# Expert 0's rows by a selection product on TensorE, with plain normalised rows scattered and the affine moved to the turned tiles

## The chip, the cores and the metric

The kernel runs on one core of one Trainium2 chip. Its time is the device time of one execution in microseconds; the profile comes from one execution, whose own time is given beside its span. TensorE multiplies into PSUM, VectorE and ScalarE work on SBUF and PSUM, POOL (GpSimd) and SP (SyncE) here mostly issue DMAs. A TensorE instruction is a weight load and a matmul; an f32 matmul that is no transpose is recorded as two.

## The reference

Two layers over 512 tokens of width 1024, all in f32: windowed attention with a context prefix and a dense SwiGLU, then a short gated convolution and a top-2-of-8 expert SwiGLU. Every sub-layer has the same form, and the last one is where the change lies:

```
h = x * (1 + sc2) + sh2                       # per column, from the conditioning vector
logits = h @ w_router; top 2 of 8; gates = softmax of the two
y[token] = sum over its 2 experts of gate * (silu(h @ w1[e]) * (h @ w3[e])) @ w2[e]
x = layer_norm(alpha * x + g2 * y)
```

`x` itself is the output of the layer norm of the convolution. The kernel holds it as a plain normalised value n and folds two affine maps over columns: one gives h from n, the other gives alpha * x, the residual of the end.

## The kernel before

**Numbers.** A product of f32 values is taken as three matmuls of a high and a low part: high x high, high x low, low x high (lines 1998 to 2000). Every weight unit of 1 MB (128 x 2048 f32) and every token tile is therefore split: ScalarE copies the high part, VectorE subtracts it for the low part.

**Experts.** The 8 experts run one after the other; each has room for 256 rows in two tiles of 128 (`tiles`, 1 or 2 by the count of its tokens), or one tile and a narrow piece of 32 or 64 rows computed in another way. An expert is 7 groups, and a group has two up units of two weight loads each (w1 and w3, units 0 to 3) and two down units (4 and 5). SP loads units into six slots (`raw`), waiting for VectorE to have used the slot (`raw_used`) and, by a list that it reads after `routed`, for a piece to have been read. ScalarE's `high(j)` and VectorE's `low_part(j)` split unit j. TensorE runs `up_first` (24 matmuls in a one-tile expert), `down` of the group before, `up_second`, `down`, with `turn_hidden` between.

**Routing.** After the last layer norm's sums, TensorE turns the normalised columns `XZ` into rows (`rows(i)`, four token tiles), ScalarE applies mean and deviation on the way to SBUF (`XR`, line 1145), and VectorE finds the two experts of each token (lines 1714 to 1732). TensorE counts tokens per expert with matmuls of ones and a triangle (lines 2341 to 2346), and VectorE makes from it each token's place in its expert (`dest_ready`, line 1767), the lists for SP (`routed`, line 1798), the places to gather from and the gates (`back_ready`, line 1812). TensorE also spreads the affine's columns over all partitions (`spread`, line 2327) and VectorE forms h in rows (`HT`, lines 1738, 1739, 1748, 1769). POOL scatters `HT` to a DRAM table `xg_d`, one row a token and choice (line 855), waits for it and loads expert 0's 256 rows into `XG` (line 874). VectorE meanwhile applies the residual's affine to `XR` in place (the second use of `affine_tile`). `HT` lies in the space of the low parts of units 2 and 3, so VectorE waits for the scatter before `low_part(2)`.

**Token tiles.** TensorE turns `XG` into four PSUM banks of two 128-column slices (`token_tiles`, line 2364), ScalarE copies the high part (`XTH`) and a narrow copy for pieces (`XTF`, lines 1167 and 1168), VectorE subtracts the low part (`XTL`, line 1832), and `up_first` waits for each tile. At the end of an expert its last group does this for the next one: three tiles, then a weight unit's split, then the fourth tile and the result's copy. POOL loads the next expert's rows into `XG` when the four tiles are turned.

All order is written by hand with semaphores; each engine's program is a list of instructions in loops.

Of the kernel before, what the change touches and what calls it, by code (L numbers as in the profile page):

```python
# [25 lines left out]
P = 128  # L26
D = 1024
# [109 lines left out]
NO_KIND = 4  # L137


def program(nc, small, xT_in, ctxT_in, rope, maskin, rconst, lnrow, w_mod, w_pre, w_moe, out):  # L140
    with ExitStack() as ctx:
# [7 lines left out]
        def put(name, shape, dt, at=None):  # L149
# [83 lines left out]
        HT = put("ht", [P, 4, D], F32, o_al)  # L233
# [76 lines left out]
        ROW = put("g2_row", [1, D], F32, r2 + 68608)  # L310
# [4 lines left out]
        row_d = nc.dram_tensor("g2_row_kept", [1, D], F32).ap()  # L315
# [32 lines left out]
        wra_ready, wsum_ready, spread_full, ht_ready = map(sem, (  # L348
            "router_scaled", "router_sums", "affine_rows_full", "ht_ready"))
# [10 lines left out]
        row_ready, row_out, xr_ready, g2_in = map(sem, ("g2_row_ready", "g2_row_out", "residual_rows", "g2_in"))  # L360
# [60 lines left out]
        XT_ORDER = (0, 1, 3, 2)  # L421

# [12 lines left out]
        def arrived_rows(i, over):  # L435

            return (YS[:, 0, :], YS[:, 1, :]) if i == over == 0 else (YG[i][0][:], YG[i][1][:])

# [265 lines left out]
        def _(sp):  # L704
# [63 lines left out]
            sp.wait_ge(xg_in, 16)  # L768
# [9 lines left out]
            def last_rows(n):  # L778
                sp.dma_start(G2R[:], row_d[0:1, :].partition_broadcast(P)).then_inc(g2_in, 16)
# [3 lines left out]
            sp.wait_ge(row_out, 16)  # L783
            sp.wait_ge(xt_full, 4 * NE)
# [22 lines left out]
        def _(pool):  # L807
# [66 lines left out]
            pool.dma_start(XG[:], rows(xg_d, 0)).then_inc(xg_in, 16)  # L874
# [5 lines left out]
            with pool.Fori(0, NE - 1) as e:  # L880
                pool.wait_ge(xt_full, e * 4 + 4)
# [31 lines left out]
        def _(act):  # L913
# [229 lines left out]
            for i in range(4):  # L1143
                act.wait_ge(tr_full, i + 1)
                act.activation(XR[:, i, :].rearrange("p (b n) -> p b n", b=2), PS[:, 2 + 2 * (i % 2):4 + 2 * (i % 2), :],
                               ACT.Identity, bias=SHIFTS[:, i:i + 1], scale=RSTD[:, i:i + 1]).then_inc(tr_free, 1)
            act.wait_ge(gate_in, 1)
# [15 lines left out]
            def token_tiles(i):  # L1163
# [62 lines left out]
            turn_e["xt"] = 4  # L1226
            for j in (2, 3, 4):
                high(j)
            act.wait_ge(spread_full, 5)
            act.activation(ROW[:].rearrange("p (b n) -> p b n", b=2), PS[0:1, 2:4, :], ACT.Copy).then_inc(row_ready, 1)  # L1230
            act.wait_ge(row_ready, 1)
            act.dma_start(row_d, ROW[:]).then_inc(row_out, 16)
# [3 lines left out]
            act.wait_ge(row_out, 16)  # L1236
# [38 lines left out]
        def _(dve):  # L1275
# [458 lines left out]
            def affine_tile(dst, i, first, second):  # L1734

                src = XR[:, i, :].rearrange("p (b n) -> p b n", b=2)
                d = dst[:, i, :].rearrange("p (b n) -> p b n", b=2)
                step(dve.tensor_tensor(d, src, PS[:, first:first + 2, :], ALU.mult))
                return dve.tensor_tensor(d, d, PS[:, second:second + 2, :], ALU.add)

            def row_tile(i):
                dve.wait_ge(tr_free, i + 1)
                affine_tile(HT, i, 0, 6).then_inc(ht_ready, 1)

            first_row = HT[:, 0, :].rearrange("p (b n) -> p b n", b=2)
            dve.wait_ge(tr_free, 1)
            dve.wait_ge(spread_full, 1)
            dve.tensor_tensor(first_row, XR[:, 0, :].rearrange("p (b n) -> p b n", b=2), PS[:, 0:2, :], ALU.mult)
            dve.wait_ge(pos_full, 1)
            dve.tensor_copy(POS_L[:], PS[:, 2, 0:4 * NE].rearrange("p (b e) -> p b e", b=NBLK)[:, :, NE - 1])  # L1750
# [17 lines left out]
            dve.wait_ge(spread_full, 2)  # L1768
            dve.tensor_tensor(first_row, first_row, PS[:, 6:8, :], ALU.add).then_inc(ht_ready, 1)
            for i in range(1, 4):  # L1770
                row_tile(i)
# [41 lines left out]
            dve.wait_ge(spread_full, 4)  # L1813
            for i in range(4):
                ins = affine_tile(XR, i, 0, 6)
            ins.then_inc(xr_ready, 1)
# [11 lines left out]
            def token_tiles(i):  # L1828
# [3 lines left out]
                dve.tensor_tensor(XTL[:, 2 * q:2 * q + 2, :].rearrange("p k n -> p (k n)"), PS[:, q, :],  # L1832
                                  XTH[:, 2 * q:2 * q + 2, :].rearrange("p k n -> p (k n)").bitcast(F32),
# [85 lines left out]
            dve.sem_inc(ys_b, 1)  # L1919
            for i in range(4):  # L1920
                token_tiles(i)
            dve.wait_ge(scattered, 16 * 8)
            low_part(2)
            low_part(3)
# [758 lines left out]
```

## Time and profile before

| what | value |
|---|---|
| median of 3 runs | 2208.92 us (2208.74 to 2209.15) |
| the profiled execution's own time | 2208.28 us |
| its span | 2206.7 us |
| TensorE busy | 2129.4 us, 96% |
| VectorE busy | 1529.2 us, 69% |
| ScalarE busy | 1138.8 us, 52% |
| DMA over the span | 516.40 MB, mean 234 GB/s |

A row of a timeline has the start, the length from the first start to the last end, engine, line, operation, output and inputs, and how many instructions are merged; in brackets stands how long the engine had been idle, and what released it. Instructions of one engine overlap a little, so the distance between starts is less than the length of one. Times count from the span's start. `SPq` is the queue that issues a DMA.

### The profile page before, as it was taken

What the parts mean: (1) busy time and instruction counts of PE and PEld (TensorE: products, weight loads), DVE (VectorE), ACT (ScalarE), POOL (GpSimd) and SP (SyncE); (2) the same over time, 40 slices, a digit from 0 to 9 for tenths busy, and PEclk for the clock granted to TensorE, in tenths of its full rate; (3) what the DMA queues carried; (4) which work ended last, traced back from release to release, by engine and by line L of the source; (5) the groups of instructions that cost most, each with busy time, mean ns of one, the idle gap of its engine ahead of it and who ended that gap; (6) DMA issues with size and microseconds to landing.
All of it is one profiled execution on the core that took longest, in us unless ns stands there. A gap on an engine that the chain in (4) does not pass through costs nothing.

```text
span 2206.7 us, 33590 instructions
## 1 busy us (share of the span) xinstructions
PE 2129.4 (96%) x12100; PEld 1701.9 (77%) x12101; DVE 1529.2 (69%) x1415; ACT 1138.8 (52%) x1290; POOL 375.4 (17%) x249
## 2 busy tenths in 40 slices
PE   6999999999999999789999999999999999999997
PEld 4866688888887988678777788888888887666785
DVE  3467766666577544689766644459999997555898
ACT  4136635222223522367655534348788876544685
POOL 0030005999991000100000000000000000000101
PEclk8999999999999999899999999999999999999998
DMA  8573023555443222499676755549999997555994
GB/s 325 205 282 129 1 99 115 191 186 199 162 177 133 77 94 77 154 356 371 264 277 267 301 196 189 197 174 401 372 382 371 381 380 291 233 215 207 378 378 170
DMA packets 78020, 516.40 MB, mean 234 GB/s; under 512 B 8961, under 2 KB 9089, under 8 KB 20866
## 3 DMA queue, kind: packets, MB, share of 16 engines
q1 hardware_dynamic: 61488, 442.98, 52.2%
q0 software_dynamic: 16464, 72.50, 8.8%
q8 instruction: 46, 0.75, 0.1%
q14 instruction: 20, 0.16, 0.0%
q10 hardware_dynamic: 2, 0.00, 0.0%
HBM read 482.94 MB, written 32.51 MB: 234 GB/s over the span
## 4 chain that ended last, share of the span: by engine, by line
PE 89%; DVE 6%; ACT 2%; issue 2%; DMA 1%; SPq 0%; DVEq 0%; ACTq 0%
PE ps L1998 26%; PE ps L2000 25%; PE ps L1999 25%; PE ps L2379 3%; PE ps L2455 2%; PE ps L2445 1%; PE ps L614 1%; PE ps L647 1%; PE ps L658 1%; DVE lo L1285 1%; PE ps L2057 1%; DVE fl L1589 1%; PE ps L2176 1%; DMA raw_pair<-w_mod 1%; DVE nrm L578 0%
## 5 line engine op out<-in xcount | busy, mean ns | idle before, releaser
L1998 PE MATMUL ps<-ah,hi 128*128 128x512 f32 (+1 forms) x768 | 285.6, 372 | 5.7 <-DVE al L1450 2.4
L1999 PE MATMUL ps<-al,hi 128*128 128x512 f32 (+1 forms) x768 | 283.8, 370 | 0.0
L2000 PE MATMUL ps<-ah,lo 128*128 128x512 f32 (+1 forms) x768 | 283.7, 369 | 0.0
L1533 DVE TENSOR_TENSOR lo<-raw,hi 128x2048 fp32r<-128x2048 f32 x112 | 255.8, 2284 | 0.0
L1533 DVE TENSOR_TENSOR lob<-raw_pair,hib 128x2048 fp32r<-128x2048 f32 x112 | 251.7, 2283 | 0.4 <-ACT hib L1030 0.4
L1533 DVE TENSOR_TENSOR loa<-raw_pair,hia 128x2048 fp32r<-128x2048 f32 x112 | 251.1, 2283 | 1.1 <-ACT hia L1030 1.1
L1285 DVE TENSOR_TENSOR lo<-raw_pair,hi 128x2048 fp32r<-128x2048 f32 x59 | 193.2, 3278 | 78.5 <-ACT hi L919 76.2
L1030 ACT ACTIVATE hia<-raw_pair 128x2048 fp32r<-128x2048 f32 x112 | 214.3, 1914 | 51.2 <-DMA raw_pair<-w_moe 51.1
L1030 ACT ACTIVATE hi<-raw 128x2048 fp32r<-128x2048 f32 x112 | 214.7, 1917 | 10.7 <-DMA raw<-w_moe 10.7
L1030 ACT ACTIVATE hib<-raw_pair 128x2048 fp32r<-128x2048 f32 x112 | 214.8, 1919 | 3.4 <-DMA raw_pair<-w_moe 3.4
L1998 PE MATMUL ps<-hia,xth 128*128 128x512 f32 x504 | 203.6, 404 | 2.1 <-issue 2.1
L1998 PE MATMUL ps<-hib,xth 128*128 128x512 f32 x504 | 202.4, 402 | 2.2 <-issue 2.2
L1998 PE MATMUL ps<-hi,hh 128*128 128x512 f32 x504 | 201.4, 400 | 2.9 <-DVE hl L1825 2.9
L1155 ACT ACTIVATE se<-ps 128x512 f32<-128x512 f32 x112 | 66.9, 598 | 257.4 <-PE ps L2000 257.4
L1999 PE MATMUL ps<-lob,xth 128*128 128x512 f32 x504 | 196.6, 390 | 1.0 <-issue 1.0
L1999 PE MATMUL ps<-lo,hh 128*128 128x512 f32 x504 | 197.4, 392 | 0.0
L2000 PE MATMUL ps<-hi,hl 128*128 128x512 f32 x504 | 197.2, 391 | 0.0
L2000 PE MATMUL ps<-hia,xtl 128*128 128x512 f32 x504 | 197.1, 391 | 0.0
L2000 PE MATMUL ps<-hib,xtl 128*128 128x512 f32 x504 | 196.9, 391 | 0.0
L1999 PE MATMUL ps<-loa,xth 128*128 128x512 f32 x504 | 196.8, 390 | 0.0
L1821 DVE TENSOR_TENSOR he<-se,ps 128x512 f32<-128x512 f32 x112 | 77.0, 687 | 170.1 <-ACT se L1155 170.0
L867 POOL DMA_DIRECT2D expert_y<-ys x7 | 5.1, 722 | 1042.6 <-DVE ys L1839 1042.6
(336 smaller groups left out, 4062.4 us busy)
## 6 DMA issues: line engine op xcount, KB each, us to landing
raw_pair<-w_moe SPq DMA_DIRECT2D x224, 1024.0 KB, 6.6
raw<-w_moe SPq DMA_DIRECT2D x112, 1024.0 KB, 6.6
raw_pair<-w_pre SPq DMA_DIRECT2D x59, 1024.0 KB, 4.8
raw_pair<-w_mod SPq DMA_DIRECT2D x20, 1024.0 KB, 7.1
raw_pair<-w_mod POOLq DMA_DIRECT2D x14, 1024.0 KB, 5.1
rawm<-w_mod POOLq DMA_DIRECT2D x14, 1024.0 KB, 5.1
dispatched_x<-zt POOLq DMA_DIRECT2D x22, 512.0 KB, 10.8
xg<-dispatched_x POOLq DMA_DIRECT2D x8, 1024.0 KB, 11.4
```

Of the source, the lines that this page charges most:

```text
L614: return pe.matmul(PSF[:, at:at + BLK * n], Q[rows_, j, b * BLK:(b + 1) * BLK], keys[rows_], start=True, stop=True, skip_group_check=True)
L647: ins = pe.transpose(PSF[:, 3072 + (i - a) * BLK:3072 + (i - a + 1) * BLK], PR[2 * (p % 2) + f][:, c * BLK:(c + 1) * BLK], ident)
L1030: act.activation(HI_OF[j], raw8(r), ACT.Copy).then_inc(hi_ready[h], 1)
L1155: act.activation(SE[:], up_view(q, 0), ACT.Silu).then_inc(se_ready, 1)
L1285: dve.tensor_tensor(LO[h][:], RAW[r][:], HI[h][:].bitcast(F32), ALU.subtract).then_inc(raw_used[r], 1)
L1533: dve.tensor_tensor(LO_OF[j], raw8(r), HI_OF[j].bitcast(F32), ALU.subtract).then_inc(raw_used[r], 1)
L1821: dve.tensor_tensor(HE[:], SE[:], up_view(q, 1), ALU.mult).then_inc(he_ready, 1)
L1998: pe.matmul(outp, wh, ah, start=first, stop=False, skip_group_check=True)
L1999: pe.matmul(outp, wh, al, start=False, stop=False, skip_group_check=True)
L2000: return pe.matmul(outp, wl, ah, start=False, stop=last, skip_group_check=True)
L2379: ins = pe.matmul(outs[m * j:m * (j + 1), :, 0:wide], XTF[:, k, 0:m], RAWU[q][:, :, k, wide * j:wide * (j + 1)], start=(k == 0), stop=(k = ...
L2455: ins = pe.matmul(PS[m * c:m * (c + 1), 6, 0:wide], HF[:, k, 0:m], w[:, k, wide * c:wide * (c + 1)], start=False, stop=True, skip_group_ch ...
```

## The change

1. TensorE turns all four row tiles into banks of their own (`ROW_BANKS`), three of them ahead of the counting. `spread` goes. The 16 columns of the residual's affine and the 8 of g2 are turned into 24 short rows, copied by ScalarE and written to DRAM.
2. `HT` goes: POOL scatters `XR`, the plain normalised rows, as soon as the places are known.
3. VectorE makes for each token tile a 128 x 256 selection matrix `FIRST` (1 where the token is expert 0's row of that number). TensorE forms expert 0's turned tiles as `XR`^T x `FIRST`, f32, summed over four token tiles (`first_tiles`). `XG` isn't loaded for expert 0, and SP doesn't wait for it.
4. ScalarE applies h's affine on the turned tiles, for every expert: two 128 x 256 activations with a scale and a bias per partition from PSUM into `XG`'s own space (`scaled_tile`), then the two copies from there; VectorE subtracts from there too. `XG` is thus free when VectorE has read it (`xtl_ready`), for which POOL and SP now wait.
5. The residual's affine leaves the routing. In expert 2 (`SCALED_AT`) POOL loads the coefficients, the same 8 KB on all partitions, into `XG`'s space; VectorE scales and shifts one tile of `XR` ahead of each of four groups; after that POOL loads expert 3's rows.

The core of the diff:

```diff
-            pool.dma_start(XG[:], rows(xg_d, 0)).then_inc(xg_in, 16)
-            with pool.Fori(0, NE - 1) as e:
-                pool.wait_ge(xt_full, e * 4 + 4)
+            with pool.Fori(0, SCALED_AT) as e:
+                pool.wait_ge(xtl_ready, e * 4 + 4)
                 next_rows(e)
                 store(e, e + 1, True)
+            pool.wait_ge(row_out, 32)
+            pool.wait_ge(xtl_ready, SCALED_AT * 4 + 4)
+            pool.dma_start(NEWC[:], kept(0, 2).rearrange("p o (a n) -> p (o a) n", a=2)).then_inc(coef_in, 16)
+            pool.wait_ge(xr_ready, 4)
...
             for i in range(4):
-                pool.wait_ge(ht_ready, i + 1)
+                pool.wait_ge(tr_free, i + 1)
                 for c in range(2):
                     pool.indirect_dma_start(xg_d[:, :], bass.IndirectOffsetOnAxis(ap=DI[:, c, i:i + 1], axis=0),
-                                            HT[:, i, :], None).then_inc(scattered, 16)
+                                            XR[:, i, :], None).then_inc(scattered, 16)
...
@@ ScalarE: rows kept, then token_tiles
+            act.wait_ge(rows_turned, 1)
+            act.activation(COEF_ROWS[:], PS[0:2 * KD, 4, 0:P], ACT.Copy)
+            act.activation(G2_ROWS[:], PS[0:KD, 4, P:2 * P], ACT.Copy).then_inc(row_ready, 1)
+            act.wait_ge(row_ready, 1)
+            act.dma_start(row_d[0:2 * KD, :], COEF_ROWS[:]).then_inc(row_out, 16)
+            act.dma_start(row_d[2 * KD:3 * KD, :], G2_ROWS[:]).then_inc(row_out, 16)
...
                 act.wait_ge(xt_full, t.n("xt"))
-                act.activation(XTH[:, 2 * q:2 * q + 2, :].rearrange("p k n -> p (k n)"), PS[:, q, :], ACT.Copy)
-                act.activation(XTF[:, 2 * q:2 * q + 2, :],
-                               PS[:, q, :].rearrange("p (k n) -> p k n", k=2)[:, :, P:P + PIECE_MAX],
+                for k in (2 * q, 2 * q + 1):
+                    ins = act.activation(scaled_tile(q)[:, k % 2, :], PS[:, q, (k % 2) * CAP:(k % 2 + 1) * CAP],
+                                         ACT.Identity, bias=COEF[:, 3, 1, k:k + 1], scale=COEF[:, 3, 0, k:k + 1])
+                ins.then_inc(xtm_ready, 1)
+                act.wait_ge(xtm_ready, t.n("xtm"))
+                act.activation(XTH[:, 2 * q:2 * q + 2, :], scaled_tile(q), ACT.Copy)
+                act.activation(XTF[:, 2 * q:2 * q + 2, :], scaled_tile(q)[:, :, P:P + PIECE_MAX],
                                ACT.Copy).then_inc(xth_ready, 1)
...
@@ VectorE: routing, then the start of the experts
+            step(dve.memset(ONE0[:], 1.0))
+            step(dve.tensor_tensor_scan(IOTA0[:], ONE0[:], ONE0[:], -1.0, ALU.mult, ALU.add))
             dve.wait_ge(pos_full, 1)
+            step(dve.tensor_copy(POS_F[:], PS[:, 2, 0:4 * NE].rearrange("p (b e) -> p b e", b=NBLK)[:, :, 0]))
+            for i in range(4):
+                ins = dve.tensor_scalar(FIRST[:, i, :], IOTA0[:], POS_F[:, i:i + 1], MM[:, i, 0:1], ALU.is_equal, ALU.mult)
+            ins.then_inc(first_ready, 1)
...
+            token_tiles(0)
+            low_part(2)
+            token_tiles(1)
+            low_part(3)
+            token_tiles(2)
+            token_tiles(3)
+            def residual_rows(i):
+                step(dve.tensor_tensor(XR[:, i, :], XR[:, i, :], NEWC[:, 0, :], ALU.mult))
+                dve.tensor_tensor(XR[:, i, :], XR[:, i, :], NEWC[:, 1, :], ALU.add).then_inc(xr_ready, 1)
...
@@ TensorE
+            def first_tiles(i):
+                q = XT_ORDER[i]
+                for k in (2 * q, 2 * q + 1):
+                    for b in range(NBLK):
+                        ins = pe.matmul(PS[:, q, (k % 2) * CAP:(k % 2 + 1) * CAP], XR[:, b, k * P:(k + 1) * P],
+                                        FIRST[:, b, :], start=b == 0, stop=b == NBLK - 1, skip_group_check=True)
+                ins.then_inc(xt_full, 1)
...
                 with pe.If(e < 1):
+                    pe.wait_ge(first_ready, 1)
                     pe.wait_ge(tr_free, 4)
+                    for i in range(4):
+                        if i == 3:
+                            pe.wait_ge(dest_ready, 1)
+                        first_tiles(i)
                     pe.wait_ge(routed, 1)
-                    pe.wait_ge(xg_in, 16)
-                    pe.wait_ge(xr_ready, 1)
-                    pe.wait_ge(row_ready, 1)
-                    for i in range(4):
-                        token_tiles(i)
```

## Rows read from the trace of the kernel before

**Rows 1.** Busy time by stretch: us, PE, PEld, DVE, ACT, POOL, PEclk, DMA share, GB/s.
```profile
960.00:1062.00 102.00, 102.00 (x464) 83.95 (x464) 96.38 (x61) 81.30 (x73) 0.00 (x0) 1.00 0.96 370
1250.00:1480.00 230.00, 229.73 (x1051) 190.35 (x1050) 109.96 (x72) 94.75 (x89) 3.05 (x6) 1.00 0.54 198
```

**Rows 2.** The chain that ended last, around expert 0's start: start, us, what.
```profile
940.68 3.65 PE ps L2369 x16
...
950.35 2.17 issue
952.51 0.50 PE ps L1998
```

**Rows 3.** Timeline of VectorE in the routing.
```profile
912.86 0.16 DVE L1750 COPY pos_last<-ps 128x4 f32<-128x4 f32 x1 [0.30 <-PE ps L2345]
...
915.27 0.17 DVE L1767 CAST di<-df 128x8 uint32<-128x8 f32 x1
...
924.02 0.15 DVE L1772 COPY rf<-ov 128x1 f32<-128x1 f32 x1
...
930.70 0.16 DVE L1812 TENSOR_TENSOR gate_last<-df 128x4 f32<-128x4 f32 x1
...
939.18 1.22 DVE L1739 TENSOR_TENSOR xr<-xr,ps 128x1024 f32<-128x1024 f32 x1
```

**Rows 4.** Timeline of ScalarE in the routing.
```profile
915.62 3.59 ACT L1145 ACTIVATE xr<-ps,shifts,rstd 128x1024 f32<-128x1024 f32 x3 [5.87 <-PE ps L2323]
...
925.66 1.89 ACT L1030 ACTIVATE hi<-raw 128x2048 fp32r<-128x2048 f32 x1
```

**Rows 5.** Timelines elsewhere, for prices of like instructions.
```profile
2181.76 1.88 PE L2488 MATMUL ps<-yg,small 128*128 128x512 f32 x4
...
2173.35 0.69 DVE L1871 TENSOR_TENSOR_SCAN iota<-one 128x256 f32<-128x256 f32 x1
...
2174.68 1.37 DVE L1875 TENSOR_SCALAR pick<-iota,pos_last,gate_last 128x256 f32<-128x256 f32 x4
...
358.48 4.04 ACT L959 ACTIVATE xz<-xz,coef 128x256 f32<-128x256 f32 x8
```

**Rows 6.** Timelines of POOL and SP behind the scatter.
```profile
931.51 0.77 POOL L874 DMA_DIRECT2D xg<-dispatched_x  x1 [4.10 <-DMA dispatched_x<-ht,di]
...
939.25 1.02 SPq L756 DMA_DIRECT2D raw_pair<-w_moe  x2
```

**Rows 7.** TensorE by stretches of 2 us: us, PE busy, PEclk, DMA share, GB/s.
```profile
908.00:910.00 2.00, 2.00 (x12) 0.50 0.73 274
...
940.00:942.00 2.00, 1.32 (x7) 0.50 0.75 233
```

**Rows 8.** Timelines of ScalarE at four seams: the first turned tiles, then the fourth.
```profile
1601.44 0.60 ACT L1167 ACTIVATE xth<-ps 128x512 fp32r<-128x512 f32 x1
...
1602.08 0.63 ACT L1167 ACTIVATE xth<-ps 128x512 fp32r<-128x512 f32 x1
...
1606.10 0.60 ACT L1167 ACTIVATE xth<-ps 128x512 fp32r<-128x512 f32 x1 [0.76 <-PE ps L2369]
...
1245.12 0.60 ACT L1167 ACTIVATE xth<-ps 128x512 fp32r<-128x512 f32 x1 [1.73 <-PE ps L2369]
...
1483.55 0.60 ACT L1167 ACTIVATE xth<-ps 128x512 fp32r<-128x512 f32 x1 [3.21 <-PE ps L2369]
...
2057.12 0.60 ACT L1167 ACTIVATE xth<-ps 128x512 fp32r<-128x512 f32 x1 [2.87 <-PE ps L2369]
```

**Rows 9.** Timeline of VectorE at the seam into expert 4.
```profile
1606.89 0.69 DVE L1832 TENSOR_TENSOR xtl<-ps,xth 128x512 fp32r<-128x512 f32 x1 [0.44 <-ACT xtf L1168]
...
1608.63 2.28 DVE L1533 TENSOR_TENSOR lob<-raw_pair,hib 128x2048 fp32r<-128x2048 f32 x1
```

**Rows 10.** Timeline of TensorE at the seam into expert 4: up products.
```profile
1610.03 0.39 PE L1998 MATMUL ps<-hia,xth 128*128 128x512 f32 x1
...
1611.40 0.40 PE L1998 MATMUL ps<-hib,xth 128*128 128x512 f32 x1
```

More of the change, by code:

```diff
@@ L308, in program @@
         SQM = put("sqm", [P, 4], F32, o_lo + 8320)
-        ROW = put("g2_row", [1, D], F32, r2 + 68608)
+        COEF_ROWS = put("coef_rows", [2 * KD, P], F32, r2 + 68608)
+        G2_ROWS = put("g2_rows", [KD, P], F32, r2 + 69632)
+        NEWC = put("residual_coef", [P, 2, D], F32, r2 + 32768)
+        FIRST = put("first_pick", [P, 4, CAP], F32, r2 + 40960)
+        IOTA0 = put("iota0", [P, CAP], F32, r2 + 47104)
+        ONE0 = put("one0", [P, CAP], F32, r2 + 48128)
+        POS_F = put("pos_first", [P, 4], F32, o_small + 4 * SM["bmod"][0] + 576)
         PS = ctx.enter_context(nc.psum_tensor("ps", [P, 8, 512], F32))
@@ L437, in arrived_rows, with kept, scaled_tile @@
             return (YS[:, 0, :], YS[:, 1, :]) if i == over == 0 else (YG[i][0][:], YG[i][1][:])
+        def kept(a, b):
+            return row_d[a * KD:b * KD, :].rearrange("(o r) n -> o (r n)", o=1).partition_broadcast(P)
+        def scaled_tile(q):
+            return XG[:, :, 2 * q * P:(2 * q + 2) * P]
         raw_end = {}
@@ L878, in next_rows @@
                 pool.dma_start(XG[:], rows(xg_d, e + 1)).then_inc(xg_in, 16)
-            with pool.Fori(0, NE - 1) as e:
-                pool.wait_ge(xt_full, e * 4 + 4)
+            with pool.Fori(0, SCALED_AT) as e:
+                pool.wait_ge(xtl_ready, e * 4 + 4)
+                next_rows(e)
+                store(e, e + 1, True)
+            pool.wait_ge(row_out, 32)
+            pool.wait_ge(xtl_ready, SCALED_AT * 4 + 4)
+            pool.dma_start(NEWC[:], kept(0, 2).rearrange("p o (a n) -> p (o a) n", a=2)).then_inc(coef_in, 16)
+            pool.wait_ge(xr_ready, 4)
+            next_rows(SCALED_AT)
+            store(SCALED_AT, SCALED_AT + 1, True)
+            with pool.Fori(SCALED_AT + 1, NE - 1) as e:
+                pool.wait_ge(xtl_ready, e * 4 + 4)
                 next_rows(e)
@@ L1919, in _ @@
             dve.sem_inc(ys_b, 1)
-            for i in range(4):
-                token_tiles(i)
-            dve.wait_ge(scattered, 16 * 8)
-            low_part(2)
-            low_part(3)
-            with t.loop(dve, NE - 1, turn_e) as e:
+            token_tiles(0)
[7 more added lines that the diff above has]
+                dve.tensor_tensor(XR[:, i, :], XR[:, i, :], NEWC[:, 1, :], ALU.add).then_inc(xr_ready, 1)
+            with t.loop(dve, SCALED_AT, turn_e) as e:
+                with t.loop(dve, GROUPS - 1, turn):
+                    group()
+                group(e + 1)
+            group()
+            dve.wait_ge(scattered, 16 * 8)
+            dve.wait_ge(coef_in, 16)
+            for i in range(4):
+                residual_rows(i)
+                group()
+            with t.loop(dve, GROUPS - 6, turn):
+                group()
+            group(SCALED_AT + 1)
+            with t.loop(dve, NE - 2 - SCALED_AT, turn_e, SCALED_AT + 1) as e:
                 with t.loop(dve, GROUPS - 1, turn):
@@ L2315, in rows @@
             def rows(i):
-                if i < 2:
-                    pair(1 + i)
-                else:
-                    pe.wait_ge(tr_free, i - 1)
-                if i == 2:
-                    pe.wait_ge(dest_ready, 1)
                 for k in range(KD):
-                    ins = pe.transpose(PS[:, 2 + 2 * (i % 2) + k // 4, (k % 4) * P:(k % 4 + 1) * P],
+                    ins = pe.transpose(PS[:, ROW_BANKS[i] + k // 4, (k % 4) * P:(k % 4 + 1) * P],
                                        XZ[:, k, i * P:(i + 1) * P], ident)
                 ins.then_inc(tr_full, 1)
-            def spread(bank, col):
-                for k in range(KD):
-                    ins = pe.matmul(PS[:, bank + k // 4, (k % 4) * P:(k % 4 + 1) * P],
-                                    col[:, k:k + 1].to_broadcast([P, P]), ident, start=True, stop=True,
-                                    skip_group_check=True)
-                ins.then_inc(spread_full, 1)
+            pair(1)
             rows(0)
-            pair(0)
-            spread(0, COEF[:, 3, 0, :])
+            pair(2)
+            rows(1)
+            pe.wait_ge(shift_ready, 5)
+            rows(2)
             pe.wait_ge(tr_free, 1)
@@ L2347, in _ @@
             ins.then_inc(pos_full, 1)
-            pe.wait_ge(shift_ready, 5)
-            spread(6, COEF[:, 3, 1, :])
-            for i in range(1, 4):
-                rows(i)
-            pe.wait_ge(ht_ready, 4)
-            spread(0, COEF[:, 3, 2, :])
-            spread(6, COEF[:, 3, 3, :])
-            pe.wait_ge(tr_free, 4)
-            spread(2, MOD[:, 0, 88:96])
+            pair(0)
+            rows(3)
+            pe.wait_ge(tr_free, 2)
+            pe.transpose(PS[0:2 * KD, 4, 0:P], COEF[:, 3, 2:4, :].rearrange("p a k -> p (a k)"), ident)
+            pe.transpose(PS[0:KD, 4, P:2 * P], MOD[:, 0, 88:96], ident).then_inc(rows_turned, 1)
             def arrived(j):
```

61 lines of the change are left out of this document (18 added, 43 removed).

## The prediction

> **What bounds the kernel now.** I read the trace from the large to the small: busy time by stretches, the chain that ended last around the edit, then the order of instructions on each engine there and at the seams between experts.
>
> In the experts TensorE is the bound: 102.00 of 102.00 us of expert 0's middle and 229.73 of 230.00 us of expert 2's [rows 1]. VectorE is nearly full beside a one-tile expert (96.38 of 102.00 us), but has 120 us to spare in expert 2, whose two row tiles double TensorE's work. DMA runs at a share of 0.96 in the first and 0.54 in the second. So what starts the experts earlier moves the end one for one, and every wait of TensorE inside them is added to the end.
>
> The start of the experts is set elsewhere. The chain there is VectorE's affine of the rows, then TensorE's 16 turns at 940.68, and expert 0's first products of 24 matmuls, over at 950.35; a hole of 2.17 us with no releaser follows, and the second up unit starts at 952.51 [rows 2]. I take 952.51 as the mark to move.
>
> **The change part by part: the start.** *TensorE ahead of the counting* turns three row tiles instead of one and a spread (24 transposes for 8 and 16 records), so the counts still land where VectorE reads them, at 912.86 [rows 3]. The fourth tile's 8 turns (about 0.9 us) end near 913.8. ScalarE's row activations took 3.59 us for three, to 919.21 [rows 4]; the banks are now distinct, so the last is over 1.2 us (3.59 / 3) after the last turn, at about 915.05.
>
> *VectorE* loses the first multiply of 1.2 us ahead of the counts; the new memset and scan (0.69 us for the scan [rows 5], less for the memset) take its place at no cost. Behind the counts it gains a copy (0.15 us) and four comparisons, 1.37 us [rows 5]: the destinations, over at 915.44 [rows 3], come at 916.95. From there the seven affine instructions up to 924.02 are gone, so the routing chain starts 7.07 us earlier: the release of the weight queue comes at about 921.3 and the gates, over at 930.86 [rows 3], at 923.8. The eight residual affines behind them, up to 939.18 + 1.22 = 940.40 [rows 3] and straight on the chain, leave the stage.
>
> *The selection product* is 32 f32 matmuls of 256 columns. Four records of 512 columns, two to a matmul, take 1.88 us, 0.43 us apart [rows 5]; so 64 records of half the width cost 64 x 0.215 = 13.7 us, from 915.1 to 928.9. Lower bound 7.3 us, if a record cost as one of 128 columns does (16 took 3.65 us [rows 2] at a granted clock of 0.50 [rows 7], so 0.114 us at the full one); upper bound 27.5 us, at the lower clock (a rival below). I take 13.7: the row is of the same kind of matmul.
>
> *ScalarE* was over with the fifth weight unit at 925.66 + 1.89 = 927.55 [rows 4]. It now starts that run 4.16 us earlier and does two small copies and two DMA issues first (estimated 1.4 us; from nothing, if they fitted into a wait, to 2). So it is free at 924.8, behind the gates at 923.8. A turned tile there cost 0.64 us of ScalarE before, wide and small copy together (from 1601.44 to 1602.08 [rows 8]). Both stay, now from SBUF. Ahead of them come two 128x256 activations with scale and bias columns and a wait on their end: eight such took 4.04 us [rows 5], so 0.49 us apart and 0.6 us for one, 1.1 us to the end of the second, on an SBUF source. Together 1.74 us; 1.7 if PSUM is the cheaper source, 1.85 if SBUF slows the copies. I take 1.8. The four tiles are ready at 926.6, 928.4, 930.2 and 932.0. VectorE subtracts each in 0.69 us with two 2.28 us low parts between, and ends near 933.7. TensorE, free since 928.9, follows with six matmuls a tile, 1.37 us (from 1610.03 to 1611.40 [rows 10]); the last six end at 935.9 (tiles three and four in a row from 933.1).
>
> The hole of 2.17 us lies where TensorE's code branches over work that this expert lacks, in its first pass. The order of code is the same, so I keep the hole: the mark goes from 952.51 to 938.1, a gain of 14.4 us; 16.6 without the hole. The Trainium skill ("Runtime: NRT & Kernel Launch", section Instruction fetch mechanics) says that a taken branch out of the prefetched pages has to wait for a DMA fetch. By that rule the hole comes back and the start gives 14.4; without it, 16.6. The trace shows the hole and names no releaser, so it agrees without proving it.
>
> *Queues.* SP no longer waits for XG, so next weights start at 921.3 instead of 939.25 [rows 6], amid the scatter, which had drained before POOL went on at 931.51 [rows 6]. POOL's wait for it now delays only XG of expert 1, needed at expert 0's end. TensorE's wait on the destinations before the fourth product tile is met (916.95 against 925). The low half of unit 2 and 3 no longer waits for the scatter, since its buffer is not the scatter's source.
>
> **The seams.** The heavier tile also runs at the seven later experts' starts. There ScalarE turns three tiles, does a weight unit, then the fourth tile. Each tile costs 1.15 us more (1.8 less 0.64), so tiles 0 to 2 delay the fourth by 3.45 us less ScalarE's wait before it, and its own 1.15 follows: 4.6 us less the wait. The wait was 0.76 us into expert 4, about the same into 1, 5 and 6, 1.73 into 2, 3.21 into 3 and 2.87 into 7 [rows 8]. VectorE's last subtraction, a 1.2 us result copy and the low half of unit 3 are all queued behind that tile. The slack after it: the last subtraction was over at 1607.58 and TensorE took it at 1610.03, 2.45 us later; the low half was over at 1610.91 and the second up unit started at 1611.40, 0.49 us later [rows 9, 10]. A next expert with one tile and no pieces (3, 4, 5, 7) feels the smaller slack: 0.9 + 3.3 + 3.3 + 1.2 = 8.7. One with pieces or two tiles (1, 2, 6) has more TensorE work before its second unit, and feels the larger: 1.4 + 0.4 + 1.4 = 3.2. That is 11.9; with 1.7 us a tile 9.1, with 1.85 13. I take 11.5, since PSUM sources are a little cheaper.
>
> *Residual rows in expert 2*: eight instructions of 1.2 us, 2.4 us in each of four groups, beside VectorE's spare 120 us [rows 1]: nothing. In a one-tile expert, with 5.6 us free in 102, some 8 of the 9.6 us would show. The 1 MB coefficient load goes on POOL's queue behind expert 1's store, at a DMA share of 0.54: nothing. XG for expert 3 waits for it, and is needed only when expert 2 ends.
>
> **Sum.** 11.5 - 14.4 = -2.9 us on the profiled execution's 2208.28 us: 2205.4. That execution lay 0.64 us under the median shown, so 2206.0 on the median's scale. A measurement tells about 0.2%, 4.4 us, from no change; the forecast lies inside.
>
> **The rivals.**
> *The start gives more, or a tile costs less*: no hole (16.6) and 1.7 us a tile (9.1): -7.5, so 2201.4. For it: TensorE waits for tiles ahead of the hole, in which code could arrive. Against it: the same branches.
> *The seams are hidden*: all 14.4 us stay, 2194.5. For it: ScalarE has idle time in every expert. Against it: a slack of 0.49 us [rows 9, 10].
> *The weights come late* in expert 0. At 938 the queues have been given the rest of the scatter, four to five weight units and XG, against three units and XG at the mark before. At 385 GB/s (370 at a share of 0.96 [rows 1]) up to 2.7 MB are left over, 7 us (estimated from 1 MB a unit). It bites from the point where unit 2 or 3 lands later than 8 us after the mark. 2209 to 2213. Against it: SP starts 18 us earlier, the mark comes 14 us earlier, and units 0 and 1 are first in line.
> *Slower: the product at 1.2 GHz.* The granted clock was 0.50 while TensorE was busy at 908 to 910, behind a stretch of one- and nine-column matmuls, and again at 940 to 942, after it had waited for VectorE [rows 7]. At that level throughout, the product takes 27.5 us, to 942.6; up products and hole put the mark at 950.4. 11.5 - 2.1 = +9.4: 2218.3. It breaks even if the product ends at 931 + 3, that is after 19 us, and is slower by 4.4 us from 23 us. Against it: the wait between the turned rows and the product is just over 1 us, and a drop for one stretch is hidden by the tiles at 932. The Trainium skill ("TensorE: Matmul & The Clock Gate", section What's actually happening) holds that activity, not the code, releases the throttle; rows at both levels agree, and by it the dense product lifts its own clock.
>
> **How the numbers follow.** Forecast (2203 to 2209) 0.45; more gain 0.22; hidden seams 0.08; late weights 0.13; slow clock 0.06; something unforeseen and slower 0.06. Faster by over 0.2%: 0.22 + 0.08 and a fifth of the forecast, 0.39. Slower: 0.06 + 0.06 and a third of the late weights, 0.17. The rest, 0.44, within. From 2200 to 2213 about 0.2 is left out.
>
> **What would show it.** Right: the second up unit of expert 0 near 938 with the product's 64 records over by 929; ScalarE's turned tile at 1.8 us; TensorE waiting 3 us at the seams into experts 4 and 5 and about 1 us into 1, 3, 6 and 7; no new wait in expert 2. Wrong: a mark past 942, a granted clock of 0.50 through the product, or seams without waits.

## The result and the profile after

The changed kernel takes 2225.74 us (median of 4 runs, 2224.93 to 2227.07), the kernel before took 2209.03 us beside it (4 runs, 2208.74 to 2210.73): a ratio of 1.0075 with a 95% interval of 1.0057 to 1.0092, 16.7 us slower. The forecast was 2206.0. The profiled execution took 2227.07 us with a span of 2225.4 us, 18.7 more than before.

Where the 18.7 us arose is read from two kinds of marks in both traces: the start of expert 0's second up unit ("the mark"), and the start of TensorE's turn of the fourth tile at each seam. Each row tells by how many us the stretch between two marks is longer than in the kernel before. What a seam costs comes behind the turn, so the row of an expert runs from its own turn to the next expert's, and the row of expert 1 from the mark to expert 2's turn. The last column is the first experiment, told below.

| stretch | forecast | changed kernel | product ahead of the loop |
|---|---|---|---|
| start, to the mark | -14.4 | -4.7 | -6.4 |
| into expert 1 | +1.4 | +3.8 | +4.0 |
| into expert 2 | +0.4 | +0.4 | +0.4 |
| into expert 3 | +0.9 | +2.6 | +0.7 |
| into expert 4 | +3.3 | +9.5 | +3.1 |
| into expert 5 | +3.3 | +4.7 | +3.1 |
| into expert 6 | +1.4 | +1.5 | +1.7 |
| into expert 7, and the end | +1.2 | +0.9 | +0.9 |

The chain that ended last, around expert 0's start (start, us, what), answers to [rows 2]:

```profile
915.44 1.21 ACT xr L1169
916.65 7.02 issue
923.67 15.74 PE ps L2394 x64
...
944.87 2.96 issue
```

The last row tile is ready at 916.65. The product starts 7.02 us later, and the chain names nothing it waited for (`issue` is time in which an engine waits for nothing that the profile shows). The hole that the kernel before had ahead of the second up unit (2.17 us) is still there, at 2.96. VectorE was not the cause; its timeline in the routing, against [rows 3]:

```profile
914.58 0.16 DVE L1767 COPY pos_first<-ps 128x4 f32<-128x4 f32 x1 [1.56 <-PE ps L2365]
...
918.48 0.17 DVE L1788 CAST di<-df 128x8 uint32<-128x8 f32 x1
...
925.30 0.16 DVE L1829 TENSOR_TENSOR gate_last<-df 128x4 f32<-128x4 f32 x1
```

The comparisons were over at 916.16 and the destinations, which only the fourth product tile needs, at 918.65. Counts, destinations and gates stand 1.7 us behind the forecast, as the turns ahead of the counts lasted until 912.93. GpSimd and SyncE, against [rows 6]: the weights are asked for 13.8 us earlier than before (18 were forecast), and the scatter's end delays only the next expert's rows.

```profile
945.13 0.77 POOL L892 DMA_DIRECT2D xg<-dispatched_x  x1 [16.26 <-DMA dispatched_x<-xr,di]
...
925.48 2.24 SPq L772 DMA_DIRECT2D raw_pair<-w_moe  x2
```

At the seams ScalarE's turned tile went up as priced. Its timeline into expert 5, where [rows 8] had a turned tile every 0.64 us:

```profile
1735.68 1.02 ACT L1198 ACTIVATE xg<-ps,coef 128x256 f32<-128x256 f32 x2
1736.73 0.63 ACT L1202 ACTIVATE xth<-xg 128x512 fp32r<-128x512 f32 x1
1737.27 0.29 ACT L1203 ACTIVATE xtf<-xg 128x128 f32<-128x128 f32 x1
1737.47 1.00 ACT L1198 ACTIVATE xg<-ps,coef 128x256 f32<-128x256 f32 x2
```

From 1735.68 to 1737.47 is 1.79 us. But TensorE's timeline shows two holes of another kind, into expert 3 and into expert 4 (the start of the latter answers to [rows 10]):

```profile
1491.24 0.50 PE L2029 MATMUL ps<-hib,xth 128*128 128x512 f32 x1 [2.73 <-issue]
...
1607.62 0.60 PE L2385 MATMUL ps<-small,xg 128*128 128x128 f32 x4
1615.50 0.79 PE L2029 MATMUL ps<-hia,xth 128*128 128x512 f32 x1 [7.28 <-issue]
1616.09 0.63 PE L2030 MATMUL ps<-loa,xth 128*128 128x512 f32 x1
```

Into expert 4 the operands were there, by VectorE's timeline against [rows 9]: the low parts of the first three tiles were ready by 1609.75, the last tile's at 1613.32, and the up units restart only at 1615.50.

```profile
1612.63 0.69 DVE L1845 TENSOR_TENSOR xtl<-xg,xth 128x512 fp32r<-128x512 f32 x1 [0.67 <-ACT xtf L1203]
...
1614.37 2.28 DVE L1563 TENSOR_TENSOR lob<-raw_pair,hib 128x2048 fp32r<-128x2048 f32 x1
```

Busy time by stretches (us, PE, PEld, DVE, ACT, POOL, PEclk, DMA share, GB/s), against [rows 1] and [rows 7]:

```profile
960.00:1062.00 102.00, 102.00 (x467) 84.03 (x466) 96.50 (x62) 81.55 (x73) 0.00 (x0) 1.00 0.93 359
1250.00:1480.00 230.00, 229.73 (x1051) 190.36 (x1050) 119.42 (x79) 95.54 (x93) 5.11 (x9) 1.00 0.55 205
...
924.00:940.00 16.00, 16.00 (x68) 13.76 (x68) 7.71 (x12) 8.39 (x16) 3.84 (x4) 0.90 0.99 376
...
1606.00:1620.00 14.00, 6.72 (x23) 5.17 (x22) 7.82 (x7) 9.21 (x14) 3.81 (x7) 0.76 0.73 256
```

The steady stretches are unchanged: the 9.5 us of residual rows are in expert 2 (VectorE 109.96 to 119.42) and TensorE's 229.73 us there did not move. Around the hole into expert 4 the granted clock was 0.76 on average, and 0.50 from 1616 to 1620, right behind it; there matmuls stood 0.43 us apart instead of 0.23 for ten of them, another 2 us. The summary of TensorE's waits (line, releaser: us in total, times, longest) and the row of q8, an instruction queue (packets, MB, share), put it together:

```profile
PE ps L2029 <- issue: 16.8, 11, 7.3
PE ps L2394 <- issue: 8.1, 1, 8.1
```

```profile
q8 instruction: 55, 0.90, 0.2%
```

25 us of TensorE's standstill have no releaser; before, it was 8.0. The instruction queue moved 55 packets, 46 before. From 1606 to 1616 it moved three, and in the same ten microseconds of the kernel before none.

### The profile page after: what moved, and what is told of

It is laid out like the page before. It is cut to its first block, busy times and chain, and to the rows that moved or that the text cites. A ratio compares the mean times of both kernels' runs of the same rounds, so it can differ in the third digit from the quotient of the medians.

```text
span 2225.4 us, 33508 instructions
## 1 busy us (share of the span) xinstructions
PE 2141.8 (96%) x12070; PEld 1707.1 (77%) x12071; DVE 1522.0 (68%) x1414; ACT 1171.5 (53%) x1355; POOL 374.6 (17%) x249
## 4 chain that ended last, share of the span: by engine, by line
PE 86%; DVE 5%; ACT 4%; issue 2%; DMA 1%; SPq 0%; DVEq 0%; ACTq 0%
PE ps L2029 25%; PE ps L2031 24%; PE ps L2030 24%; PE ps L2404 3%; PE ps L2480 2%; PE ps L630 1%; PE ps L663 1%; PE ps L2470 1%; PE ps L674 1%; ACT xg L1198 1%; DVE lo L1315 1%; PE ps L2394 1%; ACT hib L1054 1%; DVE fl L1619 1%; PE ps L2088 1%
## 5 line engine op out<-in xcount | busy, mean ns | idle before, releaser
L1838 DVE TENSOR_TENSOR hl<-ps,hh 128x512 fp32r<-128x512 f32 x112 | 77.3, 690 | 141.0 <-ACT hf L1190 140.9
```

The costliest lines, as they stand in the source:

```text
L1838: dve.tensor_tensor(HL[:].rearrange("p a n -> p (a n)"), PS[:, 2 * q, :], HH[:].rearrange("p a n -> p (a n)").bitcast(F32), ALU.subtract). ...
```

## The experiments

Theory "code" says that TensorE stood because its next instructions had not arrived: the block with the product lies behind the bodies of the expert loop, and the change moved all of TensorE's later code. The rivals are late operands ("operand") and ScalarE's longer tiles ("ScalarE"). That q8 carries TensorE's instructions is read from the runs: where only TensorE's code was reordered (the block at the head of the loop, below), q8 alone moved more packets, while the other instruction queue stayed at 22.

**The product ahead of the loop.**

```diff
+            pe.wait_ge(first_ready, 1)
+            pe.wait_ge(tr_free, 4)
+            for i in range(4):
+                if i == 3:
+                    pe.wait_ge(dest_ready, 1)
+                first_tiles(i)
+            pe.wait_ge(routed, 1)
-            with pe.Fori(0, NE + 1) as e:
+            with pe.Fori(1, NE + 1) as e:
                 by_count(e)
-                with pe.If(e < 1):
...
```

> Edit: expert 0's product and its waits stand in straight line ahead of TensorE's expert loop, which now counts from 1, so no register load and no branch over the two expert bodies lies between TensorE's last coefficient turn and the product. Theory 'code' (the 8.05 us ahead of the product are TensorE getting to it, a register load and two taken branches over the expert bodies; no operand was late): the product begins at about 916.7 instead of 923.67, all of the start moves with it, about 7 us, and the time is about 2218.5; the expert code also lies at other places, so the holes of 2.73 and 7.28 us marked issue in experts 3 and 4 may move or go, which would give down to 2208. Theory 'operand' (the product waits for something that another engine finishes at about 923.5, such as the placements, the rows or the destinations): the product stays at 923.7 and the time at 2225.7 within 1 us.

Measured: 2216.81 us (5 runs, 2215.7 to 2220.1), 1.0039 of the kernel before (1.0025 to 1.0053), with 43 packets in q8. TensorE's timeline:

```profile
915.57 15.74 PE L2394 MATMUL ps<-first_pick,xr 128*128 128x256 f32 x64 [1.17 <-ACT xr L1169]
935.63 0.49 PE L2029 MATMUL ps<-hia,xth 128*128 128x512 f32 x1 [4.33 <-issue]
...
946.08 0.52 PE L2029 MATMUL ps<-hib,xth 128*128 128x512 f32 x1 [3.10 <-issue]
...
1609.75 0.50 PE L2029 MATMUL ps<-hia,xth 128*128 128x512 f32 x1 [1.00 <-DVE xtl L1845]
1613.32 0.50 PE L2029 MATMUL ps<-hib,xth 128*128 128x512 f32 x1 [1.91 <-DVE lob L1563]
```

The product now waits for its row tile alone and starts right after it: the 7 us were the way to the block. What is left at the seam into expert 4 is two waits that end on VectorE, 2.9 us of the 3.1 in the table. The way into the loop and to its first body still costs: TensorE stands 4.33 us, the last low part ended at 933.96, and the first up unit starts 1.67 us later; its 24 matmuls take 7.35 us at a granted clock of 0.76 (from 936 to 943), for 5.46 us in the changed kernel. So the mark gains 6.4 us and not 4.7 + 7.0.

**The old tile steps under the new TensorE code.**

```diff
-                for k in (2 * q, 2 * q + 1):
-                    ins = act.activation(scaled_tile(q)[:, k % 2, :], PS[...], ACT.Identity, bias=..., scale=...)
...
-                act.activation(XTH[:, 2 * q:2 * q + 2, :], scaled_tile(q), ACT.Copy)
+                act.activation(XTH[:, 2 * q:2 * q + 2, :].rearrange("p k n -> p (k n)"), PS[:, q, :], ACT.Copy)
```

> Edit: ScalarE and VectorE split the turned tiles out of the PSUM bank as in the kernel before, so the expert inputs are the normalised rows without scale and shift (that part of the computation is left out); TensorE's code is that of the changed kernel, instruction for instruction. Theory 'code': the seams lose only what ScalarE's three extra steps per tile cost them, about 11 us by my forecast's sum, while the 8.05 us ahead of the product and the hole of 7.28 us marked issue at the entry of expert 4 stay: about 2214, and both holes in the trace. Theory 'ScalarE' (all 22.7 us lost at the seams come from the longer tile steps, the hole at expert 4 too): that hole is gone and the time is about 2203 or, if the start's hole goes as well, 2196.

Measured: 2211.98 us (10 runs, 2207.42 to 2217.71), 1.0016 (1.0005 to 1.0026). TensorE's timeline keeps the two large holes:

```profile
922.06 15.80 PE L2391 MATMUL ps<-first_pick,xr 128*128 128x256 f32 x64 [7.57 <-issue]
...
1608.31 0.79 PE L2026 MATMUL ps<-hia,xth 128*128 128x512 f32 x1 [8.10 <-issue]
```

With ScalarE's work gone, the marks into experts 2, 3, 5 and 6 lie as far apart as before (122.48 us for 122.55 into expert 3), while expert 4 costs 9.9 us. "ScalarE" falls for the two large holes. The hole of 2.73 us into expert 3 is gone, though TensorE's code is the same, so that one needs more than the place of the code. What the longer tiles cost, with that hole, is the 13.0 us between the two ratios.

**The changed kernel with TensorE's code shifted.**

```diff
+            never = pe.alloc_register("never")
+            pe.reg_mov(never, 0)
+            with pe.If(pe.snap(never, min_val=0, max_val=1) > 0):
+                for _ in range(40):
+                    pe.matmul(PS[0:2, 5, 0:2], SEL[:], SEL[:], start=True, stop=True, skip_group_check=True)
             pe.wait_ge(silc_ready, 1)
```

> Edit: the changed kernel with 40 matmuls that never run, behind a branch at the very beginning of TensorE's program, so that all of TensorE's later code lies about 160 instructions further on, near to where it lies in the kernel before; no work, wait or order differs. Theory 'code': the holes marked issue at experts 3 and 4 (2.73 and 7.28 us, with 2.2 us of slow clock behind) change place or size, and the time falls by up to 12 us, to 2214 to 2224; the seam stalls that end on VectorE stay, and so does the 8.05 us ahead of the product, within 2 us. Theory 'operand' or 'ScalarE' (holes come from work on other engines): the trace is the same and the time is 2225.7 within 1.5 us.

Measured: 2216.9 us (6 runs, 2214.76 to 2222.75), 1.0038 (1.0025 to 1.0052): by the two ratios 8.2 us less than the changed kernel, through code that never runs. TensorE's timeline, from the slowest of the six executions (2222.75 us):

```profile
925.13 15.62 PE L2399 MATMUL ps<-first_pick,xr 128*128 128x256 f32 x64 [8.09 <-issue]
...
1616.19 0.50 PE L2029 MATMUL ps<-hia,xth 128*128 128x512 f32 x1 [1.05 <-DVE xtl L1845]
1619.77 0.49 PE L2029 MATMUL ps<-hib,xth 128*128 128x512 f32 x1 [1.91 <-DVE lob L1563]
```

The way to the block stays at 8.09, the hole into expert 4 is gone, the one into expert 3 is 0.81 us and ends on VectorE, and the instruction queue moved 46 packets as in the kernel before. Between marks, expert 3 costs 0.7 us here instead of 2.6 and expert 4 4.1 instead of 9.5; in this execution the start and expert 1 lose 4.7 us more than in the changed kernel. Only the place of the code differs, so the hole into expert 4 comes from it. The one into expert 3 needs both this place and ScalarE's longer tiles, as it is missing without either.

**The kernel before, shifted likewise** (24 matmuls instead of 40).

> Edit: the kernel before with 24 matmuls that never run, behind a branch at the very beginning of TensorE's program, so that its expert code lies about 100 instructions further on, near to where the changed kernel has it; no work, wait or order differs. Theory 'code': holes marked issue of 2 to 8 us, which the kernel before does not have, come up at a seam or two, and the time grows by 2 to 12 us, to 2211 to 2221. Theory 'operand' or 'ScalarE': nothing changes, 2209 within 1.5 us.

Measured: 2205.95 us (10 runs, 2203.44 to 2210.14), 0.9994 (0.9984 to 1.0003). The holes did not come, though the queue moved 51 packets instead of 46. So this shift alone does not make them, and more packets do not always mean a hole; the changed kernel also has a block of 32 matmuls where the kernel before had 16 turns at the end of the loop. Which of the two decides was not taken apart.

**The block at the head of the loop's body.**

```diff
             with pe.Fori(0, NE + 1) as e:
-                by_count(e)
                 with pe.If(e < 1):
                     pe.wait_ge(first_ready, 1)
...
                     pe.wait_ge(routed, 1)
+                by_count(e)
```

> Edit: inside TensorE's expert loop, the block with expert 0's product stands ahead of the register load and the two expert bodies instead of behind them. Theory 'code' (getting to the block costs a register load and two taken branches over the bodies): the product begins at about 917, as in the kernel with the product ahead of the loop (915.57), and the 8 us come back behind it: the pass of the loop that does nothing but branch over both bodies and back now lies between the product's end (about 932.5) and the first up matmul, which comes at 939 to 942 instead of 935.63; the time is 2219 to 2226, the spread being the places of the later holes. Rival theory 'loop' (entering the counted loop at all costs the 8 us, not the bodies or the load): the product still begins at about 923 and the time is 2225 within 2 us.

Measured: 2323.51 us (4 runs, 2318.38 to 2325.0), 1.0516 (1.0501 to 1.0531). The mechanism was right and the size far off. TensorE's timeline and the instruction queue:

```profile
915.96 14.05 PE L2394 MATMUL ps<-first_pick,xr 128*128 128x256 f32 x64 [1.17 <-ACT xr L1169]
...
954.49 0.79 PE L2029 MATMUL ps<-hia,xth 128*128 128x512 f32 x1 [24.48 <-issue]
...
1664.82 0.79 PE L2029 MATMUL ps<-hia,xth 128*128 128x512 f32 x1 [18.44 <-issue]
...
2172.66 0.79 PE L2029 MATMUL ps<-hia,xth 128*128 128x512 f32 x1 [18.37 <-issue]
```

```profile
q8 instruction: 103, 1.69, 0.3%
```

The product starts at once, so entering the loop by itself costs nothing; the pass that only branches over the two bodies and back cost 20.3 us of the 24.48 beyond the last low part. And every seam now has to branch over the product's block: 2.2 to 15.4 us each on the chain, with 48 packets more than in the changed kernel.

**Rows scaled before the scatter again, in expert 0's groups.** From here on I look for a version that keeps the start and drops the seams' price.

```diff
+            def scattered_row(i):
+                step(dve.tensor_tensor(XG[:, i % 2, :], XR[:, i, :], YS[:, 0, :], ALU.mult))
+                dve.tensor_tensor(XG[:, i % 2, :], XG[:, i % 2, :], YS[:, 1, :], ALU.add).then_inc(ht_ready, 1)
...
+            group()
+            dve.wait_ge(rowc_in, 16)
+            for i in range(4):
...
+                scattered_row(i)
+                group()
```

> Edit: the kernel with the product ahead of the loop, and scale and shift put back on the rows: VectorE makes the scaled rows in the second to fifth group of expert 0 (coefficients broadcast from DRAM into the result tile, rows into the row tile, two at a time, GpSimd scatters them there), and from expert 1 on ScalarE splits the turned tiles straight out of PSUM as in the kernel before; only expert 0's four tiles get scale and shift on ScalarE. Theory 'seams' (beside the start and the code holes, all that the change loses is ScalarE's 0.9 us more per tile at the seven seams): every seam is as long as in the kernel before (178.0 falls back to 175.0, 125.7 to 122.6), the start's 6.4 us stay, and the time is about 2202.5, faster than both kernels. Rival theory 'elsewhere' (a part of the 12 us at the seams comes from other things the change moved: the rows' load for the next expert, the wait for the product's successor in GpSimd's queue, or TensorE's code): the seams stay 1 us or more longer each and the time is 2206 to 2213.

Measured: 2204.28 us (9 runs, 2199.36 to 2207.44), 0.9976 (0.9966 to 0.9987). The seams are as before (175.05, 238.42, 122.47, 122.49, 122.48, 205.73 us between marks, for 174.98, 238.42, 122.55, 122.57, 122.56, 205.90), so ScalarE's tiles are all that the seams lose beside code. But the mark's 6.7 us shrank to 1.0 at the first seam. TensorE's timeline in expert 0:

```profile
965.41 0.44 PE L2503 MATMUL ps<-small,he 128*128 128x128 f32 x2 [0.90 <-DVE he L1846]
...
983.92 0.44 PE L2503 MATMUL ps<-small,he 128*128 128x128 f32 x2 [1.03 <-DVE he L1846]
...
1002.43 0.44 PE L2503 MATMUL ps<-small,he 128*128 128x128 f32 x2 [1.02 <-DVE he L1846]
```

VectorE, full in that expert, hands about 1 us of each row tile's 2.4 us on to TensorE.

**The same rows on GpSimd.**

```diff
+            pool.wait_ge(xtl_ready, 4)
             for i in range(4):
...
+                pool.tensor_tensor(XG[:, i % 2, :], XR[:, i, :], YS[:, 0, :], ALU.mult).then_inc(ht_ready, 1)
```

> Edit: as the kernel with the rows scaled in expert 0, but GpSimd makes the scaled rows (eight steps of 128 x 1024, two per row tile) instead of VectorE; nothing else differs. Theory 'VectorE full' (in expert 0's groups of 18.4 us VectorE is busy 95% of the time, so 2.4 us more in a group stopped TensorE for about 1 us in each of four, and the start's gain shrank from 6.7 us at the second up unit to 1.0 us at the first seam): the three stops of 0.9 to 1.03 us ahead of the turned hidden tiles go, the gain at the first seam is 4 to 6 us, and the time is about 2200. Rival theory 'port' (the two engines get in each other's way, so GpSimd's steps slow VectorE's low parts): VectorE's low parts of 2.28 us grow in that stretch, TensorE stops again, and the time is 2204 or above.

Measured: 2207.31 us (11 runs, 2202.53 to 2212.87), 0.9994 (0.9983 to 1.0004): by the two ratios 4 us more than on VectorE, though the ends of the intervals overlap. The mark lay at 941.46, 11.1 us ahead of the kernel before, and by the first seam nothing of it was left (0.1 us behind). The groups of VectorE from 940 to 1005 (busy, mean ns), then GpSimd's timeline:

```profile
L1582 DVE TENSOR_TENSOR loa<-raw_pair,hia 128x2048 fp32r<-128x2048 f32 x6 | 18.6, 3138 | 0.0
L1582 DVE TENSOR_TENSOR lob<-raw_pair,hib 128x2048 fp32r<-128x2048 f32 x6 | 18.3, 3086 | 0.0
```

```profile
935.35 2.38 POOL L877 TENSOR_TENSOR xg<-xg,ys 128x1024 f32<-128x1024 f32 x1
...
979.22 4.35 POOL L877 TENSOR_TENSOR xg<-xg,ys 128x1024 f32<-128x1024 f32 x1
```

The rival "port" holds as to the effect: a low part takes 3.1 us instead of 2.28, and GpSimd's step 4.35 instead of 2.38, while both run.

**More TensorE work ahead of the loop's entry**, on top of the last.

```diff
+            for b in range(5):
+                pe.matmul(PS[:, 6, 0:CAP], XR[:, b % 4, 0:P], FIRST[:, b % 4, :], start=True, stop=True, ...)
             pe.wait_ge(routed, 1)
```

> Edit: as the kernel before it in this call, with five more matmuls of 128 x 256 behind expert 0's product, into a PSUM bank that nothing reads then, about 2.5 us of work in TensorE's wait for the last split tile. Theory 'clock' (expert 0's first up unit runs at a granted clock of about 0.75 because TensorE stood still for 4.4 us ahead of it): the hole shrinks to about 2 us, the first up unit runs at full clock from its start or sooner, and the kernel gains 1 to 2 us against the one without: about 2198.5. Rival theory 'hole' (TensorE's way into the loop takes its time behind whatever work came last): the first up unit begins as much later as the five matmuls take, 1 to 2.5 us, the clock falls all the same, and the time is 2201 to 2202.

Measured: 2207.57 us (11 runs, 2202.17 to 2208.88), 0.9984 (0.9975 to 0.9993), the intervals of the two overlapping. TensorE's timeline:

```profile
936.03 0.79 PE L2056 MATMUL ps<-hia,xth 128*128 128x512 f32 x1 [4.25 <-issue]
```

The hole is as long behind the five matmuls as in the kernels without them (3.96 to 4.83; the trace puts the shortest down to a wait on VectorE), the first up unit starts 3.5 us later than in the last kernel, and the granted clock from 935 to 945 was 0.83. So "hole" holds: TensorE's way into the loop and to its first body takes its 4 us behind whatever came last.

**The rows where VectorE waits.**

```diff
+            dve.wait_ge(rowc_in, 16)
+            scattered_row(0)
             first_tiles(0)
             low_part(2)
             first_tiles(1)
             low_part(3)
             first_tiles(2)
             first_tiles(3)
+            for i in range(1, 4):
+                scattered_row(i)
```

> Edit: as the kernel with the rows scaled on VectorE in expert 0, but at another place: one row tile ahead of the first split tile and three behind the last, in the 9.7 us in which VectorE waits for the first up unit; two row tiles go into the 8 KB that the sixth weight unit's low part takes later, so VectorE waits for their scatter ahead of that low part in the first group. Theory 'VectorE full' (only in expert 0's steady groups is there no room for the rows): no stops of 1 us ahead of the turned hidden tiles, the gain of the start (6.4 us at the second up unit, 5.5 at the first seam in the kernel with the product ahead of the loop) is kept at all seams, and the time is 2202 to 2203 beside 2208.5 of the kernel before. Rival theory 'scatter' (the rows in the borrowed 8 KB leave too late, 10 us from issue to landing, and VectorE stands at that low part): a wait on the scatter of 1 to 6 us in the first group, TensorE stops behind it, and the time is 2204 to 2209.

Measured: 2200.94 us (5 runs, 2199.38 to 2202.17), 0.9962 (0.9949 to 0.9976): faster than both kernels, by 8.2 us than the kernel before. VectorE's timeline:

```profile
932.99 1.28 DVE L1872 TENSOR_TENSOR xtl<-xg,xth 128x512 fp32r<-128x512 f32 x2
934.19 1.22 DVE L1962 TENSOR_TENSOR ht<-xr,ys 128x1024 f32<-128x1024 f32 x1
...
940.23 1.22 DVE L1963 TENSOR_TENSOR xg<-xg,ys 128x1024 f32<-128x1024 f32 x1
944.21 0.69 DVE L1853 TENSOR_TENSOR he<-se,ps 128x512 f32<-128x512 f32 x1 [2.75 <-ACT se L1195]
```

One row tile fits ahead of the first split tile and three between the last one and the first gated unit, with 2.75 us to spare; no wait on the scatter shows. The mark lies at 946.22, 6.3 us ahead of the kernel before, and the fourth tile's turns stay 5.4 to 5.7 us ahead at the first six seams.

## Why the prediction was wrong

*The product's start: missed, and this is the step that failed first.* The forecast put the product's 64 records at 915.1, "just over 1 us" behind the turned rows. It came at 923.67: 1.55 us of it because the turned rows themselves were late, 7.02 because the block stands behind a register load and the two expert bodies. In the kernel before the block stood at the same place, and TensorE waited there for the rows' affine and their load anyway:

```profile
940.68 3.65 PE L2369 MATMUL ps<-small,xg 128*128 128x128 f32 x16 [8.92 <-DVE xr L1739]
```

I counted what the block waited for and not the way to it; [rows 2]'s hole of 2.17 us, which I did put down to branches, was priced as the only one.

*The product's length: near.* 13.7 us forecast (13.8 from 915.1 to 928.9), 15.74 measured at a granted clock of 0.90; at full clock, in the kernel with the block first, 14.05.

*From product to mark: as forecast within 0.8 us.* 9.2 us forecast, 8.42 measured, with the hole grown from 2.17 to 2.96. Together: 8.57 + 1.94 - 0.78 = 9.7 us, the gap between 14.4 and 4.7.

*"The order of code is the same, so I keep the hole": missed.* The order was the same, the places were not. Into experts 3, 4 and 5 the changed kernel lost 9.9 us more than the one with the product ahead of the loop. Of these, 8.4 are in experts 3 and 4, with the two code holes and the low clock behind the second; the shifted copy got back 8.2. The other 1.6 are in expert 5, where the granted clock was 0.83 from 1748 to 1758 behind the same two waits on VectorE that cost no clock in the other (1.00 from 1738 to 1748); the shifted copy has that drop too (0.83 from 1745 to 1755), so it is not shown to come from the code.

*The seams' price: held, but for expert 1.* ScalarE's tile is 1.79 us (1.8 forecast). Without code holes, in the kernel with the product ahead of the loop, the seams cost 13.8 us against 11.5: experts 2 to 7 9.8 against 10.5 worked out there, expert 1 4.0 against 1.4. Into expert 1, TensorE stood 0.76 us for the last tile and again for the hidden unit's halves (0.97 and 1.59), which I had credited with slack that it lacks.

*Residual rows, coefficient load, queues: held.* Expert 2 costs 0.4 us, and the weights came in time.

*The rivals.* Late weights, a product at the low clock throughout and hidden seams did not happen. The only one with TensorE's own code in it had the known hole go away; none had new holes, though the forecast named the cause: the Trainium skill ("Runtime: NRT & Kernel Launch", section Instruction fetch mechanics) says that a taken branch out of the prefetched pages waits for a DMA fetch, in blocks of 16 KiB. The runs agree: 55 packets carried 0.90 MB, 16.4 KB each, and the kernel with a block to branch over at every seam moved 103 packets and had a hole at each seam. I used that rule for the hole I saw and not for the ones the change would make.

The sum: 9.7 us at the start, 8.4 of code holes at the seams, 1.6 of clock in expert 5 and 2 of the seams' own price (expert 1 above its forecast, the others a little below) make the 21.6 us, within rounding, between the forecast's -2.9 and the profile's +18.7.

What stays open: how the 7 us divide between the register load and the two branches, how ScalarE's tiles and the place of the code together make the hole into expert 3, and what about the loop's end makes the changed kernel, and not the one before, lose time to where its code lies.

## What to carry to other kernels

When an operand comes earlier, price the way to the instruction that takes it: a block behind a register load and branches over long bodies has a start of its own, which a wait used to hide. Here the work that runs once was best in straight line ahead of the loop (2216.81 us), worse in a branch at the end of its body (2225.74) and worst at its head (2323.51). And work moved off the start is only gained if it goes where its engine stands still: the scale and shift of the expert inputs cost 13.8 us as longer tiles at the seams, some 5 us as rows in VectorE's full groups, more on GpSimd beside VectorE, and nothing in VectorE's wait of 9.7 us.

## What the runs showed of the hardware

Instructions that never run changed a kernel's time by 8.2 us, and the order of two blocks in one loop body changed it by 97 us, with an instruction queue that went from 55 to 103 packets. A standstill for code may not be over when the code arrives: behind the hole of 7.28 us the granted clock was 0.50 (1616 to 1620), the lower of TensorE's two levels (1.2 and 2.4 GHz), and the next ten matmuls came 0.43 us apart instead of 0.23. Behind the hole of 2.73 us it was 1.00 (1491 to 1497). VectorE and GpSimd, both on f32 tiles in SBUF, slowed each other from 2.28 to 3.1 us and from 2.38 to 4.35 us a step.
